# A hybrid recurrent and attention layer on 8 cores: six first projection groups side by side, the first gate block one slot later, three features first in the up projection, the last down tile in halves

## The chip, the cores and the metric

The kernel runs on one Trainium2 chip, on all 8 cores. Each core computes one sample of the batch of 8 from start to end, with no exchange between cores. The metric is the device time of the slowest core in microseconds, the median of three runs. TensorE is called PE here, VectorE DVE, ScalarE ACT, GpSimd POOL, SyncE SP, as in the profile.

## What is computed

```python
def reference(x, c, ...):                                   # x (8, 2048, 1024), c (8, 1024)
    mod = silu(c) @ ada_w + ada_b                           # sh1, sc1, g1, sh2, sc2, g2
    h = modulate(rmsnorm(x, norm1_g), sh1, sc1)             # y * (1 + sc1) + sh1
    xr, gr, q, k, v = split(h @ w_in)                       # 512 columns each
    y_rnn = rg_lru_group(xr, gr, ...)                       # conv of 4 taps, two gates, a scan, gelu(gr)
    y_att = chunk_attention_group(q, k, v, rel_bias)        # 8 heads of 64, chunks of 64, 8 chunks back
    x = x + g1 * (concat(y_rnn, y_att) @ w_out)
    h = modulate(rmsnorm(x, norm2_g), sh2, sc2)
    up = causal_dwconv(h @ w_up, ffn_conv_w, ffn_conv_b)    # 2 x 2816 columns, conv of 3 taps
    ug, uv = split(up)
    x = x + g2 * ((silu(ug) * uv) @ w_down)
    return rmsnorm(x, final_g)
```

## The kernel before

Everything lies feature-major: a tile has 128 features on the partitions and 512 tokens along them, so a sample is 4 token tiles t of 8 feature pieces kc. Matmuls are bf16, 128 by 128 weights by 512 tokens. Every engine has a written-out program, and waits on counting semaphores (`item`, `modd`, `gprod`, `dacc` and so on). There is no scheduler: tables at the top of the file (L79 to L222) say what each engine does in each slot.

**First stretch.** POOL's queue loads, in this order, x of tile 0, the modulation weights of the scale (`mods` 4 to 7, L475), `w_q` (L476), `w_k` (L477) and x of tile 1. PE sums the squares of tile 0 (L700), makes the four scale pieces with one-column matmuls (`first_modulation`, L703, matmuls L581), and then works through the list `PRE`: q and k of tile 0 (a "group" is 8 matmuls over kc into one bank, L595), the sum of tile 1's squares (`sum1`, L604), q of tile 1 with the four groups side by side over kc (`wide`, L633, matmuls L639), k of tile 1, the shift's pieces, v (L600). ACT evicts the groups q0, q2, k0, k2 (L823), DVE the others; ACT also squares tile 1 (L866), right behind the eviction of k0, and makes the root (L1001, L1003) from the sum. The normalised input `xn` of tile 1 comes from DVE (L1046).

**Slots.** 56 slots of attention follow. In slot s PE makes the scores of batch s (L663), one item out of `SLOT_ITEMS`, the values of batch s-1 (`values`, L682 and, for the denominators, L684), and the other items of the slot. Ahead of the values ACT makes the exponentials into `pb` (L927), DVE multiplies the near blocks by a table (L1210), and POOL clears a corner of each `pb` (L506). Behind the slots of `GATE_AFTER` stands a gate block: group gr0, two gate products (L694), gr1, gr2, two gate products, gr3; ACT evicts the gates with tanh (L957, L958) and uses PSUM banks that the next scores need. The recurrent branch's convolution on DVE (L1099, L1102, L1107, from the table of taps), the scans (L1166), the y product on POOL (L513) and the squares of tiles 2 and 3 on POOL (L496, table `SQUARES`) are set by slot too. SP loads x of tiles 2 and 3 (L392), POOL's queue issues the later modulation weights (L469), and an item "mod" makes one piece of them on PE.

**Up projection.** A unit is one feature piece f, one half hf of the tokens (1024) and one part (gate or value): 16 matmuls (L758), into one of three pairs of banks. ACT evicts it (L977) and takes the silu of the gate part (L986); DVE adds two taps (L1234, L1238); POOL multiplies both parts (`gate_product`, L565, multiplication L572). The order of units is `UNITS`: features in pairs, for each pair hf 0 and then hf 1, each piece's weights (`uring`) staying for both. The second norm's last two tiles are made while this begins: DVE's product (`norm2_product`, L1257, L1264), then ACT's shift (`norm2_shift`, L1012, L1015), 8 for each tile, of which ten shifts and eight products stand behind unit 0.

**Down projection.** 32 tiles of 22 matmuls (L775). For each: the residual on DVE (L1251), the square on ACT (L993), its sum on PE (`norm3_sum`, L781, L789); for eight of them the root (L1020, L1022), then the product on DVE (L1270) and the store by SP (L435).

```python
            if n == 0:                                      # ACT, up projection, L979 to L983
                norm2_root(act, h, 3, POST[-1])
                h.preload_act_table_set(T_SILU)
                for i in range(22, 32):
                    if i >= 22:
                        norm2_shift(act, h, i)
```

## Time and profile before

| | |
|---|---|
| median of three runs | 869.57 us (869.38 to 871.84) |
| the profiled execution's own time | 871.45 us |
| its span, core 2, the slowest | 869.7 us |
| spans of the 8 cores | 857.9 to 869.7 us |
| PE busy | 774.4 us, 89% of the span |
| DVE, ACT, POOL busy | 61%, 48%, 28% |
| mean granted clock of core 2 | 0.974 |
| chain that ended last | PE 74%, DVE 7%, DMA 7%, ACT 6% |

All times below are on core 2, in us from its span's start. In a row of the timeline the first number is the start of a run of equal instructions, the second its length, and the bracket at the end the idle time of the engine just before it and what ended that. `PEclk` is the granted clock as a share of full speed. A row of part 5 of the page gives busy time and mean ns of one, then the idle time before.

### The profile page before, as it was taken

Reading aid. Unit: us, or ns where it says so; the run is one execution under the profiler, and the core shown is the slowest. Engines: PE = TensorE matmul, PEld = TensorE weight load, DVE = VectorE, ACT = ScalarE, POOL = GpSimd, SP = SyncE. Lnnn points to the kernel's source line nnn. Section 1 sums busy time; section 2 is a strip of 40 time slices with the busy share of each in tenths; the row PEclk is TensorE's granted clock in tenths of the full one; section 3 lists DMA queues with packets and bytes.
Section 4 is the critical chain, followed back from the end, with each engine's and each line's share of the span. In section 5 each row is a group of like instructions: output and inputs, shape, how many; then the busy total and the mean of one; then the engine's idle time right before and its main releaser. Section 6 shows DMA issues by size and latency. Waiting matters only on the chain.

```text
span 869.7 us, 12871 instructions; the slowest of 8 cores (857.9 to 869.7 us)
## 1 busy us (share of the span) xinstructions
PE 774.4 (89%) x4248; PEld 347.1 (40%) x4328; DVE 533.9 (61%) x716; ACT 420.1 (48%) x541; POOL 247.5 (28%) x263
## 2 busy tenths in 40 slices
PE   2499798599898797797999999999999999999994
PEld 0244344234333333342444444444444444444442
DVE  1345647638737759767888888878888741223224
ACT  4135688378578475457544554454455431111111
POOL 4001401611301449521555444444443320000000
PEclk9999899899899999998999999999999999999998
DMA  9999806214813274491453354311331330043323
...
DMA packets 34336, 81.47 MB, mean 94 GB/s; under 512 B 3808, under 2 KB 3936, under 8 KB 32480
## 3 DMA queue, kind: packets, MB, share of 16 engines
...
HBM read 101.34 MB, written 16.78 MB: 136 GB/s over the span
## 4 chain that ended last, share of the span: by engine, by line
PE 74%; DVE 7%; DMA 7%; ACT 6%; issue 5%; POOL 1%; DVEq 0%; ACTq 0%; another core or an unknown queue 0%; SPq 0%; POOLq 0%
PE psum L758 34%; PE psum L775 17%; PE psum L595 8%; PE psum L626 4%; DMA w_q<-w_in 3%; PE psum L600 3%; DMA xt<-x_in 2%; PE psum L682 1%; PE psum L663 1%; ACT pb L927 1%; DMA mods<-ada_w 1%; DVE ntmp L1264 1%; PE psum L684 1%; DVE t_B L1166 1%; DVE pb L1210 1%
## 5 line engine op out<-in xcount | busy, mean ns | idle before, releaser
L758 PE MATMUL psum<-h,uring 128*128 128x512 bf16 x1380 | 305.2, 381 | 7.9 <-DVE cacc L1238 6.5
L758 PEld LDWEIGHTS psum<-h,uring 128*128 128x128 bf16 x1408 | 138.2, 98 | 174.6 <-issue 10.0
L775 PE MATMUL psum<-gbuf,wdn 128*128 128x512 bf16 x689 | 156.1, 379 | 0.7
L1234 DVE SCALAR_TENSOR_TENSOR cacc<-psum,prm,cacc 128x1023 f32<-128x1023 f32 x88 | 112.8, 1281 | 52.1 <-ACT cacc L977 51.9
L977 ACT ACTIVATE cacc<-psum,prm 128x1024 f32<-128x1024 f32 x88 | 105.8, 1204 | 74.3 <-PE psum L758 74.3
L572 POOL TENSOR_TENSOR gbuf<-cacc,cacc 128x1024 bf16<-128x1024 f32 x44 | 103.9, 2360 | 119.3 <-DVE cacc L1238 74.4
L1238 DVE SCALAR_TENSOR_TENSOR cacc<-psum,prm,cacc 128x1022 f32<-128x1022 f32 x88 | 112.5, 1278 | 4.6
L775 PEld LDWEIGHTS psum<-gbuf,wdn 128*128 128x128 bf16 x704 | 68.9, 98 | 83.1
L1251 DVE SCALAR_TENSOR_TENSOR xd<-psum,prm,xd 128x512 f32<-128x512 f32 x32 | 24.0, 751 | 116.6 <-PE psum L775 113.1
L993 ACT ACTIVATE sq<-xd 128x512 bf16<-128x512 f32 x32 | 20.2, 630 | 132.6 <-DVE xd L1251 132.6
L927 ACT ACTIVATE pb<-psum 128x2048 bf16<-128x2048 f32 (+3 forms) x48 | 59.1, 1230 | 43.3 <-PE psum L663 43.3
L626 PE MATMUL psum<-y,wo 128*128 128x512 bf16 x247 | 58.2, 380 | 1.7 <-DVE x2r L1137 0.7
L682 PE MATMUL psum<-pb,vt 128*64 128x512 bf16 (+3 forms) x224 | 34.1, 316 | 25.0 <-DVE pb L1210 13.9
L1210 DVE TENSOR_TENSOR pb<-pb,etab 128x512 bf16<-128x512 bf16 (+1 forms) x76 | 41.1, 561 | 22.4 <-ACT pb L927 12.2
L986 ACT ACTIVATE cacc<-cacc 128x1024 f32<-128x1024 f32 x44 | 46.4, 1056 | 9.2 <-DVE cacc L1241 6.6
L459 POOL DMA_DIRECT2D uring<-w_up x44 | 25.2, 576 | 80.0 <-PE psum L758 70.8
L506 POOL MEMSET pb<- 64x128 bf16 x48 | 9.5, 198 | 134.8 <-ACT pb L927 133.4
L973 ACT ACTIVATE prm<-psum 128x2 f32<-128x2 f32 x44 | 7.6, 172 | 66.9 <-PE psum L758 66.9
L1137 DVE SCALAR_TENSOR_TENSOR x2r<-psum,prm,x2r 128x512 f32<-128x512 f32 x32 | 24.4, 762 | 22.7 <-PE psum L626 22.5
L626 PEld LDWEIGHTS psum<-y,wo 128*128 128x128 bf16 x256 | 23.3, 98 | 31.2 <-issue 5.5
L600 PE MATMUL psum<-w_v,xn 128*128 128x512 bf16 x123 | 30.5, 395 | 4.1 <-DVE vt L1076 3.6
L595 PE MATMUL psum<-xn,w_gr 128*128 128x512 bf16 x125 | 33.4, 417 | 0.6 <-issue 0.6
...
## 6 DMA issues: line engine op xcount, KB each, us to landing
...
```

Of the source, the lines that this page charges most:

```text
L572: h.tensor_tensor(gbuf[f][:, half(hf)], cacc[k % 2][:], cacc[2 + k % 2][:], ALU.mult).then_inc(SEM["gprod"], 1)
L595: ins = h.matmul(b, weights[:, kc, i * 128:(i + 1) * 128], xn[t % 2][:, kc, :], start=kc == 0, stop=kc == 7)
L600: ins = h.matmul(b, xn[t % 2][:, kc, i * 128:(i + 1) * 128], w_v[:, kc, :], start=kc == 0, stop=kc == 7)
L626: ins = h.matmul(b, wo[m // 4][:, kc, m % 4 * 128:(m % 4 + 1) * 128], y[t][:, kc, :], start=kc == 0, stop=kc == 7)
L758: ins = h.matmul(bank(b0 + t % 2), uring[k % NU][:, kc, :], h2[t][:, kc, :], start=kc == 0, stop=kc == 7)
L775: ins = h.matmul(bank(DOWN_BANK[n % 4]), wdn[kc][:, m * 128:(m + 1) * 128], gbuf[kc][:, tok(t)], start=kc == 0, stop=kc == NFC - 1)
L927: h.activation(pb[s % 2][:, :, 0:n], psv[:, 0:4, 0:n], AF.Exp, scale=0.125).then_inc(SEM["exp"], 1)
L977: h.activation(cacc[part * 2 + k % 2][:], pu, AF.Identity, bias=p_fcb[:, ci:ci + 1], scale=p_fcw[:, ci * 3 + 2:ci * 3 + 3]).then_inc(SEM[" ...
L986: h.activation(cacc[k % 2][:], cacc[k % 2][:], AF.Silu).then_inc(SEM["silu"], 1)
L1210: h.tensor_tensor(p, p, etab[:, 2 * c:2 * c + 2, e0:e0 + w], ALU.mult).then_inc(SEM["near"], 1)
L1234: h.scalar_tensor_tensor(ca[:, 1:1024], pu[:, 0:1023], w1, ca[:, 1:1024], ALU.mult, ALU.add).then_inc(SEM["conv2"], 1)
L1238: h.scalar_tensor_tensor(ca[:, 2:1024], pu[:, 0:1022], w0, ca[:, 2:1024], ALU.mult, ALU.add).then_inc(SEM["conv2"], 1)
```

## The change

Six parts, called A to F:

A. POOL's queue issues `w_q` and `w_k` before `mods` 4 to 7. PE takes the six groups q0 to q3, k0 and k1 of tile 0 (`FIRST`) side by side over kc: two kc of all six behind each of the second, third and fourth scale pieces, the last two kc at the end (`side_by_side`). The scale pieces use banks 5 and 4, since the six groups hold six others. `wide` becomes `SECOND` in the same helper.

B. The first gate block stands behind slot 5, not 4; items xr0 and xr1 of tile 1, the taps of the convolution and the first recurrent steps move with it. At all four gate blocks PE makes the values of the slot ahead before the next scores.

C. POOL's squares of tile 3 stand in slots 14 to 17, not 13 to 16.

D. One item "mod" moves from slot 30 to slot 33.

E. `UNITS` begins with two groups of three features, then pairs. The ten shifts stand behind units 0 to 4, two behind each, and the eight products behind units 0 to 3. Of the gate products only the last feature's waits for the last shift.

F. The last token tile of the down projection is 16 units of 256 tokens (first the 8 left halves, then the 8 right), each with its own residual, square, sum, product and store, the root once for each half.

```diff
+FIRST = [("q", i, 0) for i in range(4)] + [("k", 0, 0), ("k", 1, 0)]
+SECOND = [("q", i, 1) for i in range(4)]
...
-GATE_AFTER = {4: 0, 19: 1, 31: 2, 43: 3}
+GATE_AFTER = {5: 0, 19: 1, 31: 2, 43: 3}
...
-MOD_BANKS = (0, 1, 2, 3, 5, 4, 5, 4)
+MOD_BANKS = (5, 4, 5, 4, 5, 4, 5, 4)
...
-for a_, slots_ in enumerate(((2, 2, 3, 3), (10, 13, 15, 17), (22, 24, 26, 29), (35, 37, 39, 41))):
+for a_, slots_ in enumerate(((2, 3, 3, 4), (10, 13, 15, 17), (22, 24, 26, 29), (35, 37, 39, 41))):
...
-SQUARES = {3: (2, (0, 1, 2)), 4: (2, (3, 4, 5)), 5: (2, (6, 7)), 13: (3, (0, 1)), 14: (3, (2, 3)), 15: (3, (4, 5)), 16: (3, (6, 7))}
+SQUARES = {3: (2, (0, 1, 2)), 4: (2, (3, 4, 5)), 5: (2, (6, 7)), 14: (3, (0, 1)), 15: (3, (2, 3)), 16: (3, (4, 5)), 17: (3, (6, 7))}
...
-UNITS = [(f, hf, part) for f0 in range(0, NFC, 2) for hf in range(2) for f in (f0, f0 + 1) for part in range(2)]
+GROUPS = [(0, 1, 2), (3, 4, 5)] + [(f, f + 1) for f in range(6, NFC, 2)]
+UNITS = [(f, hf, part) for fs in GROUPS for hf in range(2) for f in fs for part in range(2)]
...
+DOWN = [(t, m, 0, 512) for t in range(3) for m in range(8)] + [(3, m, c, 256) for c in (0, 256) for m in range(8)]
...
+        h.dma_start(out=w_q[:], in_=w_in[2]).then_inc(SEM["d_q"], 16)
+        h.dma_start(out=w_k[:], in_=w_in[3]).then_inc(SEM["d_k"], 16)
         for i in range(4, 8):
             h.dma_start(out=mods[i][:], in_=ada_w[i]).then_inc(SEM["d_m%d" % i], 16)
-        h.dma_start(out=w_q[:], in_=w_in[2]).then_inc(SEM["d_q"], 16)
-        h.dma_start(out=w_k[:], in_=w_in[3]).then_inc(SEM["d_k"], 16)
...
+        if f == NFC - 1:
+            pool.wait_ge(*shifted(31))
         h.tensor_tensor(gbuf[f][:, half(hf)], cacc[k % 2][:], cacc[2 + k % 2][:], ALU.mult).then_inc(SEM["gprod"], 1)
...
+        def side_by_side(groups, kc):
+            for it in groups:
+                kind, i, t = it
+                pe.wait_ge("d_" + kind, 16)
+                pe.wait_ge(*xn_done(t, kc))
+                weights = w_q if kind == "q" else w_k
+                ins = h.matmul(bank(item_bank(it)), weights[:, kc, i * 128:(i + 1) * 128], xn[t][:, kc, :], start=kc == 0, stop=kc == 7)
+                if kc == 7:
+                    ins.then_inc(SEM["item"], 1)
...
+        for n in range(4):
+            first_modulation(n)
+            if n:
+                side_by_side(FIRST, 2 * n - 2)
+                side_by_side(FIRST, 2 * n - 1)
+        side_by_side(FIRST, 6)
+        side_by_side(FIRST, 7)
+        for it in PRE[len(FIRST):]:
+            if it == SECOND[0]:
+                for q in FIRST[:4]:
+                    pe.wait_ge(*left(q))
+                for kc in range(8):
+                    side_by_side(SECOND, kc)
+            elif it not in SECOND:
                 item(it)
...
+            if s - 1 in GATE_AFTER:
+                values(s - 1)
             scores(s)
             for it in SLOT_ITEMS[s][:1]:
                 item(it)
-            if s:
+            if s and s - 1 not in GATE_AFTER:
                 values(s - 1)
...
-                for i in range(22, 32):
-                    if i >= 22:
-                        norm2_shift(act, h, i)
             if part == 1:
                 act.wait_ge("conv2", CONV[n - 1])
                 h.activation(cacc[k % 2][:], cacc[k % 2][:], AF.Silu).then_inc(SEM["silu"], 1)
+            if n < 5:
+                for i in (22 + 2 * n, 23 + 2 * n):
+                    norm2_shift(act, h, i)
...
+            if n < 4:
+                for i in (24 + 2 * n, 25 + 2 * n):
                     norm2_product(dve, h, i)
...
-                ins = h.matmul(bank(DOWN_BANK[n % 4]), wdn[kc][:, m * 128:(m + 1) * 128], gbuf[kc][:, tok(t)], start=kc == 0, stop=kc == NFC - 1)
+                ins = h.matmul(bank(DOWN_BANK[g % 4], w), wdn[kc][:, m * 128:(m + 1) * 128], gbuf[kc][:, t * 512 + c:t * 512 + c + w], start=kc == 0, stop=kc == NFC - 1)
...
+    def norm3_root(act, h, u):
+        _, _, c, w = DOWN[8 * u]
+        r = rstd[:, c:c + w]
+        act.wait_ge("fss", 8 * u + 8)
+        act.wait_ge("fin", 8 * min(u, 3))
+        h.activation(r, bank(4 + u % 2, w), AF.Ln, bias=EPS, scale=1.0 / D).then_inc(SEM["rstd3"], 1)
+        act.wait_ge("rstd3", 2 * u + 1)
+        h.activation(r, r, AF.Exp, scale=-0.5).then_inc(SEM["rstd3"], 1)
```

**PE, the first groups.** `xn_57` and `xn_58` are the normalised inputs of tiles 0 and 1, `mods_81` to `mods_84` the weights of the scale's pieces. Before:

```order
L581 MATMUL psum<-c_bf,mods_81 128x1 x16
L581 MATMUL psum<-c_bf,mods_82 128x1 x16
L581 MATMUL psum<-c_bf,mods_83 128x1 x16
L581 MATMUL psum<-c_bf,mods_84 128x1 x16
L595 MATMUL psum<-xn_57,w_q 128x512 x32
L595 MATMUL psum<-xn_57,w_k 128x512 x24
L604 MATMUL psum<-sq,ones_bf 128x512 x8
L595 MATMUL psum<-xn_57,w_k 128x512 x8
```

After:

```order
L596 MATMUL psum<-c_bf,mods_83 128x1 x16
L655 MATMUL psum<-xn_57,w_q 128x512 x4
L655 MATMUL psum<-xn_57,w_k 128x512 x2
L655 MATMUL psum<-xn_57,w_q 128x512 x4
L655 MATMUL psum<-xn_57,w_k 128x512 x2
L596 MATMUL psum<-c_bf,mods_84 128x1 x16
L655 MATMUL psum<-xn_57,w_q 128x512 x4
...
L655 MATMUL psum<-xn_57,w_k 128x512 x2
L610 MATMUL psum<-xn_57,w_k 128x512 x8
L619 MATMUL psum<-sq,ones_bf 128x512 x8
L610 MATMUL psum<-xn_57,w_k 128x512 x8
```

Before, all four pieces come ahead of the first group; now the groups stand between the pieces, and all six end together.

**POOL, slots 12 to 17.** `pb_85` and `pb_86` are the two buffers of probabilities, taken in turn; `sq` are the squares of tile 3. Before:

```order
L506 MEMSET pb_86 64x2x64
L496 TENSOR_TENSOR sq<-xt 128x512 x2
L513 TENSOR_TENSOR y_73<-y_73,t_B 128x512
L506 MEMSET pb_85 64x2x64
L496 TENSOR_TENSOR sq<-xt 128x512 x2
L513 TENSOR_TENSOR y_73<-y_73,t_B 128x512
L506 MEMSET pb_86 64x2x64
```

After:

```order
L519 MEMSET pb_86 64x2x64
L526 TENSOR_TENSOR y_73<-y_73,t_B 128x512
L519 MEMSET pb_85 64x2x64
L509 TENSOR_TENSOR sq<-xt 128x512 x2
L526 TENSOR_TENSOR y_73<-y_73,t_B 128x512
L519 MEMSET pb_86 64x2x64
L509 TENSOR_TENSOR sq<-xt 128x512 x2
```

One y product and one corner now stand ahead of the first two squares.

**ACT, the begin of the up projection.** `cacc0` and `cacc2` are the buffers of feature 0's gate and value part, `h2_3` is the second norm's output for tile 3. Before:

```order
L977 ACTIVATE cacc0_135<-psum,prm_43 128x1024
L1008 ACTIVATE rstd_95<-psum 128x512
L1010 ACTIVATE rstd_95<-rstd_95 128x512
L980 ACT_TABLE_LOAD
L1015 ACTIVATE h2_2_127<-ntmp0_123,prm_43 128x512
L1015 ACTIVATE h2_2_127<-ntmp1_124,prm_43 128x512
L1015 ACTIVATE h2_3_128<-ntmp0_123,prm_43 128x512
...
L1015 ACTIVATE h2_3_128<-ntmp1_124,prm_43 128x512
L973 ACTIVATE prm_43<-psum 128x2
L977 ACTIVATE cacc2_137<-psum,prm_43 128x1024
```

After:

```order
L1007 ACT_TABLE_LOAD
L1042 ACTIVATE h2_2_127<-ntmp0_123,prm_43 128x512
L1042 ACTIVATE h2_2_127<-ntmp1_124,prm_43 128x512
L1000 ACTIVATE prm_43<-psum 128x2
L1004 ACTIVATE cacc2_137<-psum,prm_43 128x1024
L1010 ACTIVATE cacc0_135<-cacc0_135 128x1024
L1042 ACTIVATE h2_3_128<-ntmp0_123,prm_43 128x512
L1042 ACTIVATE h2_3_128<-ntmp1_124,prm_43 128x512
L1000 ACTIVATE prm_43<-psum 128x2
L1004 ACTIVATE cacc1_136<-psum,prm_43 128x1024
```

Unit 1's eviction stood behind ten shifts, and now stands behind two; a third feature's units come before the other half of the tokens.

## Rows read from the trace of the kernel before

**Rows 1.** Spans and granted clock by core.

```profile
core 2: 869.7 us, clock 0.974
```

**Rows 2.** The page, part 5: weight loads of the down projection, convolution of the up projection.

```profile
L775 PEld LDWEIGHTS psum<-gbuf,wdn 128*128 128x128 bf16 x704 | 68.9, 98 | 83.1
L1234 DVE SCALAR_TENSOR_TENSOR cacc<-psum,prm,cacc 128x1023 f32<-128x1023 f32 x88 | 112.8, 1281 | 52.1 <-ACT cacc L977 51.9
```

**Rows 3.** Windows: stretch, PE, PEld, DVE, ACT, POOL busy (instructions), PEclk, DMA share, GB/s.

```profile
404.00:412.00 8.00, 5.07 (x13) 1.86 (x14) 7.51 (x6) 4.22 (x6) 2.35 (x1) 0.57 0.00 0
412.00:600.00 188.00, 187.05 (x854) 85.24 (x871) 156.65 (x164) 94.64 (x109) 88.28 (x71) 1.00 0.39 62
```

**Rows 4.** Timeline of PE, first stretch: start, length, what, idle before.

```profile
27.03 0.57 PE L581 MATMUL psum<-c_bf,mods 128*128 128x1 bf16 x16 [2.96 <-DMA mods<-ada_w]
33.83 7.99 PE L595 MATMUL psum<-xn,w_q 128*128 128x512 bf16 x31 [6.23 <-DMA w_q<-w_in]
...
46.84 2.26 PE L604 MATMUL psum<-sq,ones_bf 128*128 128x512 bf16 x8
...
51.58 7.07 PE L639 MATMUL psum<-xn,w_q 128*128 128x512 bf16 x31 [0.49 <-DVE xn L1046]
...
88.77 0.94 PE L616 MATMUL psum<-sh_bf,w_gr 128*128 128x1 bf16 x32 [0.71 <-DMA w_gr<-w_in]
```

**Rows 5.** Timeline of ACT, first stretch: the squares of tile 1.

```profile
44.14 4.43 ACT L866 ACTIVATE sq<-xt 128x512 bf16<-128x512 f32 x8
```

**Rows 6.** Timeline of PE around the first gate block.

```profile
103.97 0.30 PE L682 MATMUL psum<-pb,vt 128*64 128x256 bf16 x2 [3.27 <-DVE pb L1210]
104.08 0.30 PE L684 MATMUL psum<-pb,ones_bf 128*64 128x256 bf16 x2
...
115.82 0.34 PE L663 MATMUL psum<-qt,kt 64*128 64x256 bf16 x4 [0.94 <-ACT t_C L958]
```

**Rows 7.** Timelines of POOL, PE and DVE, slots 12 to 17.

```profile
157.87 3.08 POOL L496 TENSOR_TENSOR sq<-xt 128x512 bf16<-128x512 f32 x2 [7.75 <-DMA xt<-x_in]
...
169.58 1.15 POOL L513 TENSOR_TENSOR y<-y,t_B 128x512 bf16<-128x512 bf16 x1
...
162.36 0.43 PE L682 MATMUL psum<-pb,vt 128*64 128x256 bf16 x2 [6.03 <-POOL pb L506]
...
172.56 3.51 PE L600 MATMUL psum<-w_v,xn 128*128 128x512 bf16 x8 [2.62 <-DVE vt L1076]
...
166.53 4.69 DVE L1210 TENSOR_TENSOR pb<-pb,etab 128x512 bf16<-128x512 bf16 x2 [6.47 <-ACT pb L927]
```

**Rows 8.** Timelines of POOL, DVE and PE around slot 30.

```profile
224.70 0.59 POOL L469 DMA_DIRECT2D mods<-ada_w  x1
...
230.84 1.38 DVE L1210 TENSOR_TENSOR pb<-pb,etab 128x512 bf16<-128x512 bf16 x1
...
234.26 0.56 PE L581 MATMUL psum<-c_bf,mods 128*128 128x1 bf16 x16 [2.94 <-DMA mods<-ada_w]
...
241.05 3.62 PE L595 MATMUL psum<-xn,w_gr 128*128 128x512 bf16 x16
```

**Rows 9.** Timelines of ACT and PE, begin of the up projection.

```profile
394.07 1.52 ACT L1015 ACTIVATE h<-ntmp,prm 128x512 bf16<-128x512 f32 x2
...
402.71 1.19 ACT L977 ACTIVATE cacc<-psum,prm 128x1024 f32<-128x1024 f32 x1
...
406.93 13.24 PE L758 MATMUL psum<-h,uring 128*128 128x512 bf16 x49 [6.47 <-DVE cacc L1238]
```

**Rows 10.** Timelines of PE, DVE and ACT, end of the kernel.

```profile
848.00 4.91 PE L775 MATMUL psum<-gbuf,wdn 128*128 128x512 bf16 x22
...
858.05 0.75 DVE L1251 SCALAR_TENSOR_TENSOR xd<-psum,prm,xd 128x512 f32<-128x512 f32 x1 [3.56 <-PE psum L775]
...
861.74 5.39 DVE L1270 SCALAR_TENSOR_TENSOR xd<-xd,prm,rstd 128x512 f32<-128x512 f32 x8 [1.62 <-ACT rstd L1022]
...
860.25 0.60 ACT L1020 ACTIVATE rstd<-psum 128x512 f32<-128x512 f32 x1 [0.67 <-DVE xd L1270]
```

More of the change, by code:

```diff
@@ L91 @@
     FILL[8 + s_] += kinds
[L92 to L93 removed]
+for s_, kinds in enumerate((("xr3", "q0"), ("q1", "mod"), ("q2",), ("q3", "mod"), ("k0", "k1"), ("k2", "mod"), ("k3",), (),
+                            ("v0", "v1", "mod"), ("v2", "v3", "mod"), ("xr0",), ("xr1",), ("xr2",), ("xr3",), (), ("out",))):
     FILL[24 + s_] += kinds
@@ L431, in sync_program @@
                 load_x2(n)
-        for n in range(32):
-            t, m = divmod(n, 8)
-            sp.wait_ge("fin", n + 1)
-            h.dma_start(out=out[t, :, tok(m)], in_=xd[n % 16][:]).then_inc(SEM["d_s_%d" % (n % 16)], 16)
-            if 2 <= n < 18:
-                sp.wait_ge("d_s_%d" % (n - 2), 48)
-                load_x2(n - 2 + 16)
+        for g, (t, m, c, w) in enumerate(DOWN):
+            n = 8 * t + m
+            sp.wait_ge("fin", g + 1)
+            h.dma_start(out=out[t, :, m * 512 + c:m * 512 + c + w], in_=xd[n % 16][:, c:c + w]).then_inc(SEM["d_s_%d" % (n % 16)], 16)
+            if 2 <= g < 18:
+                sp.wait_ge("d_s_%d" % (g - 2), 48)
+                load_x2(g - 2 + 16)
         for i in range(16):
-            sp.wait_ge("d_s_%d" % i, 64)
+            sp.wait_ge("d_s_%d" % i, 64 if i < 8 else 80)
     def last_unit(hf):
@@ L631, in item @@
             ins.then_inc(SEM["item"], 1)
-        def wide():
-            pe.wait_ge("modd", 4)
-            pe.wait_ge("d_q", 16)
-            for kc in range(8):
-                pe.wait_ge(*xn_done(1, kc))
-                for it in WIDE:
-                    ins = h.matmul(bank(item_bank(it)), w_q[:, kc, it[1] * 128:(it[1] + 1) * 128], xn[1][:, kc, :], start=kc == 0, stop=kc == 7)
-                    if kc == 7:
-                        ins.then_inc(SEM["item"], 1)
+        def side_by_side(groups, kc):
[7 more added lines that the diff above has]
+                    ins.then_inc(SEM["item"], 1)
         def scores(s):
@@ L645, in scores @@
             if s == 0:
-                for it in WIDE:
+                for it in SECOND:
                     pe.wait_ge(*left(it))
@@ L765, in tensor_program @@
         pe.wait_ge("rstd2", 8)
-        for n in range(32):
-            t, m = divmod(n, 8)
-            if n >= 4:
-                pe.wait_ge("dacc", n - 3)
-            elif n == 2:
+        for g, (t, m, c, w) in enumerate(DOWN):
+            if g >= 4:
+                pe.wait_ge("dacc", g - 3)
+            elif g == 2:
                 pe.wait_ge("cact", CACT[85])
```

106 lines of the change are left out of this document (47 added, 59 removed).

## The prediction

> **What bounds the kernel now.** I read the spans first: core 2 is the slowest, at 0.974 of the full clock [rows 1], so the sum is made on it. The chain of the page gives PE 74% of the span, and PE is busy 89%. The next view is the table of windows. In the up projection PE is busy 187.05 of 188 us at full clock, DVE 156.65, ACT 94.64 [rows 3]: nothing can be won there but at the edges. It makes 871 weight loads there, one for each matmul: a pitch of 188/871 = 0.216 us, which is 512 columns at 2.4 GHz and a little. The down projection goes at the same pitch: 22 matmuls in 4.91 us, 22 x 0.216 = 4.75 and what the last one lasts beyond its pitch [rows 10]. So a change can win only where PE stands still or runs at the low clock. The timelines of PE then give the places where it stands: for scale weights and for `w_q` until 33.83 [rows 4], 3.27 and 0.94 around the first gate block [rows 6], 6.03 and 2.62 in slots 12 to 17 [rows 7], 2.94 in slot 30 [rows 8], 6.47 at the begin of the up projection [rows 9], and 11 us of tail [rows 10]. The change touches each. The terms are worked out one by one; minus is time won.
>
> **A, first stretch: +2.3.** PE had the last scale weights at 27.03 and `w_q` at 33.83, 6.8 us for one more load in POOL's queue [rows 4]. With `w_q` and `w_k` ahead, two such loads, each scale piece comes some 13 us later, the last at about 27.0 + 13.0 = 40.0. Behind it stand the last products into `xn` (about 1 us) and four kc of six groups, 24 x 0.216 = 5.2 us, so the six groups end at 46.2 at best, and at 48 if the first of them run at the low clock (before, 31 matmuls took 7.99 us, 0.26 each [rows 4]). Before, k2 was done and the sum began at 46.84; so the six groups are about as late as they were, and k2 comes behind. PE's own work is thus no gain. What decides is ACT: the squares of tile 1 stand behind the eviction of k0 in its program, and began at 44.14 [rows 5]. All six groups now end together, so k0 is evicted at 46.4 or later, the squares begin at 46.9 to 48.4, and the chain squares (4.43), sum, root, `xn` takes what it took, 51.58 - 44.14 = 7.44 us [rows 4, 5]. The second groups begin at 54.3 to 55.8; I take 54.6, +3.0. Of this 0.7 comes back, as the wait for `w_gr` (0.71 [rows 4]) is a wait for a load that no longer is late. Between +1.6 and +3.8.
>
> **B, gate blocks: 0.** The 3.27 us at 103.97 [rows 6] were values behind a near product, which DVE had put behind two convolutions. One slot later the same near product comes ahead of its values in time, but batch 4's stands behind the two moved convolutions, and the tanh evictions hold the banks as they did. So a stall of the same size stands one slot on, and ACT has the exponential of slot 4 to do besides: I take +0.7. At the three other blocks PE stands for about as long as the 0.94 of [rows 6] until ACT has left the gate banks; values like those at 103.97, begun 0.11 apart [rows 6], now stand ahead and fill some 0.25 of each: -0.75. Together 0, between -3.3 (the stall goes) and +1.7.
>
> **C, squares of tile 3: -1.6.** POOL stood until x of tile 3 came at 157.87. The y product and corner of slot 14 stood behind two squares, so PE waited 6.03 us, until 162.36. Then POOL worked without a break until 170.73; DVE's near product of slot 16, begun at 166.53, took 4.69 us and ended with it, and PE stood again, until 172.56 [rows 7]. In the change this y product and corner don't wait for x. PE passes that slot and stands at the next corner, which is behind two squares again, until the load's end + 4.4, one slot further on. But DVE still meets the row of squares: POOL's run is 1 to 2 us shorter (one y product of 1.15 is out of it), so the item that began 14.7 us behind the load's end begins 11.5 to 13.6 behind it. I take 13.1, -1.6. Ends: nothing of it comes through and another corner waits, +1; all of the 6.03 goes, -6.0. The Trainium skill ("SBUF — State Buffer", "Who interferes with whom") states that of DVE and GpSimd one takes the shared port for a whole instruction and the other blocks. By that rule the near product would slip in behind a single POOL instruction, and this item would come 3 us sooner; the row of 4.69 us shows it held through several of them [rows 7].
>
> **D, the item of slot 30: -4.5.** The load was issued at 224.70 and PE stood for it until 234.26, 2.94 us, and then ran at the low clock: from there to 241.05 are 6.8 us for a piece, scores, values, eight matmuls and four gate products [rows 8], about twice what they take at full clock. Three slots later the load has some 10 us more and is hidden. The values were ready at 230.84 + 1.38 = 232.2 [rows 8], so of the wait 2.2 goes, and of the slow stretch 2.9: 5.1. Ends: 2.2, if the clock falls all the same, and 5.1. I take 4.5, as a part of the stretch may stay slow. The piece itself only moves.
>
> **E, begin of the up projection: -7.3.** ACT came to unit 1's eviction at 402.71, since ten shifts, five pairs from 394.07 on, stood ahead of it; PE stood 6.47 us for the banks until 406.93 [rows 9]. Then the granted clock was 0.57 in 404 to 412: 13 matmuls in 5.07 us, where 5.07/0.216 = 23 go at full clock, so ten, 2.2 us, were lost [rows 3]. Behind the change one pair is done before unit 1: its eviction begins at 394.07 + 1.7 = 395.8, 6.9 us earlier, and the convolution behind it (2 x 1.281 [rows 2]) ends at about 399.6, before PE comes for its banks at 400.5. A unit is 16 x 0.216 = 3.45 us of PE. ACT's share of it is 94.64/188 x 3.45 = 1.74 [rows 3], with a pair of shifts 3.44; DVE's is 2.87, with two products like those of [rows 10], 0.67 each, 4.2. So for four units both are as full as PE or fuller, and I leave three gaps, 1.4 together: -6.5 - 2.2 + 1.4 = -7.3. Ends: -8.7 with no gap, -5.4 with gaps that bring the clock down. Groups of three take all six places of the weights' ring, yet a place is free for five units (17 us) before its next weights are read.
>
> **F, last down tile: -2.6.** 176 matmuls of 512 columns become 352 of 256. If the pitch halves, that is nothing; the pair of 256 columns in 0.11 us (103.97 to 104.08 [rows 6]) gives 352 x 0.11 - 176 x 0.216 = +0.7. I take +0.5. The tail works on 256 columns: DVE's 1023 columns take 1.281 us [rows 2] and 512 take 0.75 [rows 10], 1.04 ns a column, so a half saves 0.27. The eight last products take 5.39 us, 0.674 each, and come to 0.41: -2.1. Residual -0.27, square, Ln and Exp -0.2 each (Ln 0.60 [rows 10]), the sum's matmul -0.11: together -3.1. What is left behind the products, the last store, stays. The stores of the right halves could take up to 1 back.
>
> **The sum.** 2.3 + 0 - 1.6 - 4.5 - 7.3 - 2.6 = -13.7. The profiled execution took 871.45 us (span 869.7); that gives 857.75. The median of the runs is 869.57, 1.9 below it, so the time forecast is 855.9, said as 856.0.
>
> **The rivals.**
>
> *R1, the middle gives nothing.* The slots are a chain of hand-set dates: where the load of slot 30 no longer stops PE, the next exponential or scan may, and C may only move its stall. For it: DVE and ACT stood close to PE in all these rows. Against: 2.9 of D's 5.1 is clock. Time: 856 + 1.6 + 4.5 = 862. Chance 0.20.
>
> *R2, slots 12 to 17 free up.* If tile 3's x comes before PE arrives, C wins the 6.03 and not 1.6: 856 - 4.4, about 851. Speaks for it: A and B make PE later but not SP's load, if that isn't held by them. Against: the load waits for the buffer of tile 2, whose readers are late by the same 3 us. Chance 0.13.
>
> *R3, slower: half-width matmuls don't hide their weights.* A load of weights takes 98 ns [rows 2], a 256-column matmul 108. If load and matmul follow one another in the last tile, 352 x (0.108 + 0.098) = 72.5 us stand for 38.0: 34.5 more and about 890. The whole gain is gone from 13.6/352 = 39 ns more a matmul. Against: 32 one-column matmuls, each with a load of 128 rows, take 0.94 us, 29 ns each [rows 4], and with 512 columns the pitch of 0.216 holds no load at all. Chance 0.03. The Trainium skill ("TensorE: Matmul & The Clock Gate", Part 3, "The mechanism") states that LDWEIGHTS overlaps with matmuls in flight "only when row_grp differs". All matmuls of the down projection use all rows, so by this rule no load is hidden, before or after; the rows of 512 columns do not bear it out.
>
> *No change to speak of*, where stalls only move and A costs its 3.8: 0.03; that and a little slower: 0.01.
>
> **How the numbers follow.** The forecast's own case (853 to 860) has 0.60, R1 0.20, R2 0.13, R3 0.03, the rest 0.04. The range is 848 to 864: it takes R2 with E at its better end (851 - 1.3, and D whole), and R1 with A at +3.8. A measurement of this kernel can tell 0.3%, 2.6 us, from no change; faster by more than that 0.94, within it 0.03, slower 0.03.
>
> **What would show it.** In the profile after: the second groups (q of tile 1) begin at 54 to 56, not 51.6. A stall of 3 to 4 us at the values of slot 4 or 5. A long near product on DVE in slot 16 still, and a PE stall of 4 us at a corner. No wait for modulation weights over 0.5 us from 220 to 250, and full clock there. Units 0 to 11 of the up projection without a gap over 1 us, and the granted clock in the 8 us behind unit 3 over 0.9. 256-column matmuls of the last tile 0.108 to 0.11 us apart, and 8 us, not 11, from PE's last down matmul to the end. Wrong would be: a pitch over 0.13 there (R3 in part), squares of tile 1 that begin before 45 (A's sign), a wait of like size that follows in slots 31 to 34 (R1).

## The result, and the profile after

The changed kernel took 866.71 us (median of 6 runs, 864.51 to 867.62) beside 870.09 of the kernel before: ratio 0.9954, interval 0.9936 to 0.9972, so 4 us faster where 13.6 were forecast; outside the range of 848 to 864. Run again later (e14 below) it was at 1.0004, 0.9977 to 1.0031. Half a per cent or nothing, then. Executions in which one die ran longer at a lower clock are left out of the ratios, and in the traces of e1 and e2, which are of this kind, cores 2 and 3 are the disturbed ones.

The slowest core is another one. Core 2, on which the sum was made, did gain 6.3 us of span [rows 1]:

```profile
core 2: 863.4 us, clock 0.976
...
core 6: 865.2 us, clock 0.977
```

To see where time goes I took from the two traces the start of the first exponential of each slot, of each eviction of the up part, and of each residual of the down part, core by core, after less before. The medians over the eight cores (worked out from the traces):

| start of | after less before, us | the stretch holds | forecast of it |
|---|---|---|---|
| slot 0 | +1.5 | A | +3.0 |
| slot 4 | -0.8 | wait for `w_gr` gone, first values | |
| slot 8 | +7.8 | B | about 0 |
| slot 20 | +5.5 | C | -1.6 |
| slot 29 | +5.1 | gate block 1 | -0.25 |
| slot 36 | +3.2 | D, gate block 2 | -4.75 |
| up unit 0 | +3.9 | gate block 3 | -0.25 |
| up unit 7 | +0.4 | E | -7.3 |
| down tile 23 | +0.4 | nothing | 0 |
| end | -2.6 | F | -2.6 |

Two rows are far off: B lost 8.6 us between slots 4 and 8, and E won 3.5, not 7.3. A third, D, won 1.9 where 4.75 were forecast.

Such a row mixes cores. It is steadier to take the length of a stretch on each core and then the median; this is used for the experiments. And the forecast was made on core 2 alone. There slots 4 to 8 lost 7.6 us, slots 15 to 20 won 6.0, slots 29 to 36 won 4.1, units 0 to 7 won 2.3 and the tail 2.4.

**The stretch of B.** Timeline of PE, core 2, the rows with a wait:

```profile
104.47 0.34 PE L679 MATMUL psum<-qt,kt 64*128 64x256 bf16 x4 [1.18 <-ACT pb L958]
109.50 0.64 PE L698 MATMUL psum<-pb,vt 128*64 128x512 bf16 x2 [4.69 <-DVE y L1174]
121.51 0.55 PE L679 MATMUL psum<-qt,kt 64*128 64x512 bf16 x4 [0.49 <-ACT t_C L985]
129.81 3.40 PE L610 MATMUL psum<-xn,w_xr 128*128 128x512 bf16 x8 [3.28 <-ACT raw L865]
```

9.6 us of waits stand where [rows 6] show 4.2; the waits of 4.69 and of 3.3 to 3.5 are there on all eight cores. What holds the values at 109.50 stands on DVE, same core:

```profile
104.85 0.75 DVE L1129 SCALAR_TENSOR_TENSOR acc<-raw,prm,acc 128x512 f32<-128x512 bf16 x1
105.71 0.75 DVE L1132 SCALAR_TENSOR_TENSOR acc<-raw,prm,acc 128x512 f32<-128x512 bf16 x1
106.93 0.75 DVE L1137 SCALAR_TENSOR_TENSOR xcb<-raw,prm,acc 128x512 bf16<-128x512 bf16 x1 [0.47 <-DVE acc L1132]
107.79 0.17 DVE L1139 COPY raw<-raw 128x3 bf16<-128x3 bf16 x1
107.89 0.76 DVE L1240 TENSOR_TENSOR pb<-pb,etab 128x512 bf16<-128x512 bf16 x2
108.57 0.68 DVE L1174 TENSOR_TENSOR y<-psum,rden 128x512 bf16<-128x512 f32 x1
```

The values need the banks that the normalisation (L1174) empties, and it stands behind the near product and a convolution that runs from 104.85 to 107.96, behind another one. The wait at 129.81 is for a bank of xr that ACT has to empty; ACT had a root, the logarithm and exponential of a denominator and two decays in front of it; the last four instructions:

```profile
126.38 0.58 ACT L911 ACTIVATE rden<-psum 128x512 f32<-128x512 f32 x1
127.05 0.63 ACT L913 ACTIVATE rden<-rden 128x512 f32<-128x512 f32 x1
127.59 1.50 ACT L929 ACTIVATE t_A<-t_A,prm 128x512 f32<-128x512 f32 x2
129.00 0.67 ACT L865 ACTIVATE raw<-psum,prm 128x512 bf16<-128x512 f32 x1
```

Behind both waits the granted clock was down:

```profile
110.00:120.00 10.00, 10.00 (x47) 4.23 (x44) 2.23 (x5) 5.43 (x9) 0.00 (x0) 0.88 0.01 2
128.00:138.00 10.00, 8.19 (x72) 3.63 (x72) 6.17 (x12) 6.53 (x10) 0.20 (x1) 0.83 0.01 2
```

**The stretch of E.** The one long wait is gone (6.47 [rows 9]), but three stand in its place, 4.5 us together, and then the clock falls. Timelines of PE, DVE and POOL, core 2, and behind them the window:

```profile
404.00 3.61 PE L785 MATMUL psum<-h,uring 128*128 128x512 bf16 x16 [1.68 <-DVE cacc L1268]
408.04 1.89 PE L785 MATMUL psum<-h,uring 128*128 128x512 bf16 x8 [0.43 <-DVE cacc L1268]
412.32 12.85 PE L785 MATMUL psum<-h,uring 128*128 128x512 bf16 x51 [2.39 <-ACT h L1042]
...
393.40 1.40 DVE L1295 TENSOR_TENSOR ntmp<-x2r,rstd 128x512 f32<-128x512 f32 x2 [0.67 <-ACT h L1042]
397.84 3.44 DVE L1295 TENSOR_TENSOR ntmp<-x2r,rstd 128x512 f32<-128x512 f32 x2
403.77 1.28 DVE L1295 TENSOR_TENSOR ntmp<-x2r,rstd 128x512 f32<-128x512 f32 x2
407.55 3.43 DVE L1295 TENSOR_TENSOR ntmp<-x2r,rstd 128x512 f32<-128x512 f32 x2
...
398.13 2.60 POOL L587 TENSOR_TENSOR gbuf<-cacc,cacc 128x1024 bf16<-128x1024 f32 x1 [21.52 <-DVE cacc L1268]
407.78 2.66 POOL L587 TENSOR_TENSOR gbuf<-cacc,cacc 128x1024 bf16<-128x1024 f32 x1 [7.05 <-DVE cacc L1268]
```

```profile
412.00:420.00 8.00, 7.68 (x28) 3.16 (x29) 7.04 (x7) 4.14 (x6) 3.08 (x3) 0.79 0.21 34
```

Read the rows of DVE and POOL together: a pair of norm products takes 1.3 to 1.4 us, but 3.4 where a gate product of POOL begins 0.2 to 0.3 us after it. It is so on all eight cores: 16 pairs with a gate product beside them take 3.43 to 3.45, the 16 others 1.28 to 1.40. The first of the pair is through, the second ends only after POOL has ended (400.73 and 401.28; 410.44 and 410.98). Before the change this couldn't happen: the first gate product waited for the last shift, and all products were over by then. The line that part E takes away looked like a mere wait of POOL.

**C and F.** In slots 12 to 17 the waits of 6.03 and 2.62 [rows 7] are now 3.11 and 0.65; and the last tile's units keep half the pitch, 22 half-width matmuls in 2.40 us (852.14 to 854.54), 0.109 each, and eight products of 0.41 behind them where 0.67 stood [rows 10]:

```profile
169.87 0.25 PE L698 MATMUL psum<-pb,vt 128*64 128x128 bf16 x2 [3.11 <-DVE pb L1240]
175.09 1.89 PE L615 MATMUL psum<-w_v,xn 128*128 128x512 bf16 x8 [0.65 <-DVE vt L1106]
...
852.03 2.39 PEld L801 LDWEIGHTS psum<-gbuf,wdn 128*128 128x128 bf16 x22
852.14 2.56 PE L801 MATMUL psum<-gbuf,wdn 128*128 128x256 bf16 x22
854.54 0.27 PE L816 MATMUL psum<-sq,ones_bf 128*128 128x256 bf16 x1
...
857.43 3.25 DVE L1302 SCALAR_TENSOR_TENSOR xd<-xd,prm,rstd 128x256 f32<-128x256 f32 x8 [1.35 <-ACT rstd L1052]
```

### The profile page after: what moved, and what is told of

Its sections match the earlier page's. It is cut to its first block, busy times and chain, and to the rows that moved or that the text cites. A ratio compares the mean times of both kernels' runs of the same rounds, so it can differ in the third digit from the quotient of the medians.

```text
span 865.2 us, 13337 instructions; the slowest of 8 cores (859.2 to 865.2 us)
## 1 busy us (share of the span) xinstructions
PE 775.3 (90%) x4436; PEld 364.7 (42%) x4512; DVE 543.9 (63%) x732; ACT 421.1 (49%) x551; POOL 249.4 (29%) x263
## 4 chain that ended last, share of the span: by engine, by line
PE 75%; DVE 6%; ACT 6%; issue 6%; DMA 5%; POOL 1%; DVEq 0%; ACTq 0%; SPq 0%; POOLq 0%
PE psum L785 33%; PE psum L801 18%; PE psum L610 7%; PE psum L641 5%; DMA mods<-ada_w 3%; PE psum L615 3%; PE psum L655 2%; DMA xt<-x_in 2%; PE psum L698 2%; ACT pb L954 1%; PE psum L679 1%; DVE pb L1240 1%; PE psum L700 1%; DVE ntmp L1295 1%; PE psum L710 1%
## 5 line engine op out<-in xcount | busy, mean ns | idle before, releaser
L801 PE MATMUL psum<-gbuf,wdn 128*128 128x512 bf16 (+1 forms) x869 | 157.3, 336 | 0.6
L801 PEld LDWEIGHTS psum<-gbuf,wdn 128*128 128x128 bf16 x880 | 86.1, 98 | 66.6
L1282 DVE SCALAR_TENSOR_TENSOR xd<-psum,prm,xd 128x512 f32<-128x512 f32 (+1 forms) x40 | 25.7, 644 | 111.6 <-PE psum L801 111.6
L1020 ACT ACTIVATE sq<-xd 128x512 bf16<-128x512 f32 (+1 forms) x40 | 21.8, 545 | 129.8 <-DVE xd L1282 129.8
L698 PE MATMUL psum<-pb,vt 128*64 128x512 bf16 (+3 forms) x224 | 35.1, 326 | 22.7 <-DVE pb L1240 12.6
L1240 DVE TENSOR_TENSOR pb<-pb,etab 128x512 bf16<-128x512 bf16 (+1 forms) x76 | 38.5, 527 | 19.0 <-ACT pb L958 12.7
L610 PE MATMUL psum<-xn,w_xr 128*128 128x512 bf16 x121 | 30.4, 394 | 4.5 <-ACT raw L865 3.5
```

Source lines behind the costliest of these rows:

```text
L610: ins = h.matmul(b, weights[:, kc, i * 128:(i + 1) * 128], xn[t % 2][:, kc, :], start=kc == 0, stop=kc == 7)
L698: h.matmul(psum[heads(e), 4 * 512 + q0:4 * 512 + q0 + n], vt[g // 4 % 3][:, g % 4, hh * 64:(hh + 1) * 64], pb[s % 2][:, 2 * i + e, 0:n], s ...
L801: ins = h.matmul(bank(DOWN_BANK[g % 4], w), wdn[kc][:, m * 128:(m + 1) * 128], gbuf[kc][:, t * 512 + c:t * 512 + c + w], start=kc == 0, st ...
L1240: h.tensor_tensor(p, p, etab[:, 2 * c:2 * c + 2, e0:e0 + w], ALU.mult).then_inc(SEM["near"], 1)
```

## The experiments

The theory that I went in with: two placements, not two missing gains, cost the forecast its 10 us: DVE's and ACT's order around gate block 0, and the meeting of POOL and DVE in the up part. The rivals: the stalls are debts that come due anywhere, and ACT's load is what holds the up part.

Each ratio is to the kernel before, run on the same chip. e1 to e4 shared one chip, e5 to e8 another, e9 to e12 a third, e13 to e15 a fourth; the change ran beside none of the first twelve, so their distance from it is read from stretches first. Two lengths carry most of what follows, medians of the cores in us (worked out from the traces; e1 and e2 without cores 2 and 3):

| kernel | slot 0 to slot 8 | up unit 0 to 7 |
|---|---|---|
| before | 48.4 | 32.9 |
| the change (e14) | 55.0 (54.5) | 30.7 (30.7) |
| e8, decays later | 52.1 | 29.9 |
| e3, decays and convolutions later | 47.9 | 28.7 |
| e1, block behind slot 4 | 45.2 | 30.4 |
| e2, POOL later | 54.5 | 24.7 |
| e4, part E alone | 48.4 | 30.4 |
| e5 (e13), both mends | 45.9 (45.2) | 24.5 (24.5) |
| e11, one meeting | 45.5 | 28.2 |

**e1_gate_early: gate block behind slot 4 again.**

```diff
-GATE_AFTER = {5: 0, 19: 1, 31: 2, 43: 3}
+GATE_AFTER = {4: 0, 19: 1, 31: 2, 43: 3}
...
```

with the items, taps, decays and first recurrent steps of tile 0 as before.

> The changed kernel with part B undone in its tables: gate block behind slot 4, items, taps, first recurrent steps and decays of the first tile as before; values ahead of scores at the gate blocks stay. Theory: the moved block is what costs. Measured on the eight cores at the exponential of slot 8, the change was 2.0 us behind at slot 0 and 7.8 behind at slot 8, so the block costs 5.8; undone, slot 8 is 2 to 3 behind and the kernel 4 to 6 us faster than the change, 861 to 863. Rival: the stall is a debt to ACT and DVE that has to be paid anywhere in slots 3 to 16 (the wait for tile 3's x pays it back), so undoing it moves the time by less than 1.5: 865 to 868.

Measured: 856.57 us, ratio 0.9866 (0.9846 to 0.9887). Slot 8 began 2.9 us earlier than before, where the change was 7.8 late; from slot 0 to slot 8 it is 9.7 us faster than the change, and all six cores that are read take 45.2 to 45.5. The gain over the change, 7.6 us by the two ratios, is larger than the 4 to 6 expected; the rival is refuted.

**e3_b_slots and e8_decays: the block stays behind slot 5, its neighbours move.** e3 moves convolutions and decays, e8 only the decays:

```diff
-for a_, slots_ in enumerate(((6, 6, 7, 8, 9, 11), (20, 21, 22, 23, 25, 27), (32, 33, 34, 35, 36, 38), (44, 45, 46, 47, 48, 50))):
+for a_, slots_ in enumerate(((7, 7, 8, 8, 9, 11), (20, 21, 22, 23, 25, 27), (32, 33, 34, 35, 36, 38), (44, 45, 46, 47, 48, 50))):
...
-for a_, slots_ in enumerate(((2, 3, 3, 4), (10, 13, 15, 17), (22, 24, 26, 29), (35, 37, 39, 41))):
+for a_, slots_ in enumerate(((2, 3, 4, 5), (10, 13, 15, 17), (22, 24, 26, 29), (35, 37, 39, 41))):
```

> The changed kernel with the gate block behind slot 5 kept, but the first tile's third and fourth convolution a slot later (slots 4 and 5) and the decays in slots 7, 7, 8, 8 instead of 6, 6, 7, 8. Theory: of B's loss 4.7 us is the wait for the values of slot 4 (DVE had two convolutions ahead of the normalisation) and 3.5 us the wait for the bank of xr (ACT had two decays ahead of its eviction), each followed by low clock. Then slot 8 comes 3 to 5 us earlier than in the change, and the kernel takes 862 to 864. Rival: the block's place is wrong as such (ACT and DVE are full there), the stalls reappear at the gate block or at the decays, and slot 8 moves by less than 1.

> The changed kernel with the first tile's decays in slots 7, 7, 8, 8, the convolutions left as in the change. Of the two stalls of part B this touches only the second (3.5 us for the bank of xr behind two decays on ACT). Theory: slot 8 comes 3 to 4 us earlier than in the change (which was 8.1 behind the kernel before, 1.5 with both stalls mended), the wait for the values of slot 4 stays at 4.7; the kernel takes 1.5 to 3 us less than the change. Rival: the second stall is a follower of the first, and only the convolutions' place matters: slot 8 moves by less than 1.

Measured: e3 859.91 us, 0.9912 (0.9895 to 0.9930), slot 8 at +0.6; e8 862.38 us, 0.9937 (0.9921 to 0.9953), slot 8 at +3.6. From slot 0 to slot 8 e8 takes 2.9 us less than the change and e3 another 4.2 less. So of the 7.1 us that e3 gives back, the decays hold 2.9 and the convolutions 4.2. (The starts of slot 8 alone would give 4.2 and 3.0, but e8 reached slot 0 1.2 us ahead of the change, which its edit can't have done.) The waits of PE, core 2, first e8, then e3:

```profile
109.08 0.64 PE L698 MATMUL psum<-pb,vt 128*64 128x512 bf16 x2 [4.69 <-DVE y L1174]
...
128.43 1.89 PE L610 MATMUL psum<-xn,w_xr 128*128 128x512 bf16 x8 [1.87 <-ACT raw L865]
```

```profile
105.47 0.64 PE L698 MATMUL psum<-pb,vt 128*64 128x512 bf16 x2 [2.35 <-DVE y L1174]
...
125.68 1.67 PE L610 MATMUL psum<-xn,w_xr 128*128 128x512 bf16 x7 [1.81 <-DVE y L1174]
```

Even so the block behind slot 5 stays 2.7 us worse than behind slot 4 (e1). The two traces say where: on core 1 PE waits 4.9 us in e3 before slot 8 (0.47, 2.35, 0.48, 1.59), and from 100 to 110 the granted clock is 0.83; in e1 it waits 3.6 us (2.47, 0.53, 0.63), at full clock until 130. So some 1.3 us are waits and the rest is clock. Of e8's 2.9 us only 1.5 show in its ratio beside the change's; those two ratios are not of one chip.

**e2_pool_later: POOL's first two gate products wait for DVE's products.**

```diff
         if f == NFC - 1:
             pool.wait_ge(*shifted(31))
+        if k < 2:
+            pool.wait_ge("hn", 28 + 4 * k)
```

> The changed kernel, with POOL's first two gate products waiting until DVE has made the norm products of units 1 and 3. Theory: the up part's begin gained 2.8 and not 7.3 because POOL's gate product and DVE's pair of norm products (3.43 us where a pair alone takes 1.40) stop one another. Then each pair is 1.4 again, the gaps of PE behind the third unit (1.7, 0.4, 2.4) fall below 1, the low clock of 412 to 420 (0.79) is gone, and the kernel is 3 to 4.5 us faster than the change: 862 to 864. Rival: ACT with two shifts in a unit is what holds PE, and POOL only gets later: the gaps stay, 866 to 868.

Measured: ratio 0.9908 (0.9887 to 0.9929). Unit 0 to unit 7 takes 24.7 us on every core, 8.2 less than before, where the change takes 2.2 less. By the ratios it is 4.0 us faster than the change, as expected. Core 0 of this run, DVE, POOL and PE:

```profile
395.00 1.28 DVE L1297 TENSOR_TENSOR ntmp<-x2r,rstd 128x512 f32<-128x512 f32 x2
...
398.78 1.28 DVE L1297 TENSOR_TENSOR ntmp<-x2r,rstd 128x512 f32<-128x512 f32 x2
...
402.56 1.28 DVE L1297 TENSOR_TENSOR ntmp<-x2r,rstd 128x512 f32<-128x512 f32 x2
...
396.44 2.37 POOL L589 TENSOR_TENSOR gbuf<-cacc,cacc 128x1024 bf16<-128x1024 f32 x1 [22.66 <-DVE ntmp L1297]
403.99 2.36 POOL L589 TENSOR_TENSOR gbuf<-cacc,cacc 128x1024 bf16<-128x1024 f32 x1 [5.18 <-DVE ntmp L1297]
...
383.79 20.99 PE L787 MATMUL psum<-h,uring 128*128 128x512 bf16 x96
405.17 20.02 PE L787 MATMUL psum<-h,uring 128*128 128x512 bf16 x92 [0.39 <-ACT h L1044]
```

No pair is over 1.40 on any core, and one wait of 0.39 is left of three. ACT has all its shifts where it had them, so the rival (ACT) is refuted.

**e11_pool_one: one meeting put back.** The wait only for `k < 1`, on top of both mends (e5 below).

> e5_both with only POOL's first gate product waiting for DVE's norm products; the second may run beside the products of tile 3's last two pieces, as in the change. Theory: each meeting of a gate product and a pair of norm products costs DVE 2.1 us (3.43 against 1.28 to 1.40), so one meeting is back: one pair of 3.4 us on DVE, a gap of about 2 us on PE behind the fifth or sixth unit, with some low clock behind it, and half of what the mend won, 2 to 2.7 us, is lost: ratio 0.982 to 0.983. Rival: the second meeting falls into slack and costs nothing, 0.980.

Measured: 0.9864 (0.9838 to 0.9889). Unit 0 to unit 7 takes 24.5 us on every core of e5, and here 26.6 on three cores and 28.2 to 28.3 on five: one meeting costs 2.1 us on the ones and 3.6 to 3.7 on the others, where I had expected 2 to 2.7. Core 2, timelines of DVE, POOL and PE, then the window:

```profile
399.45 3.44 DVE L1297 TENSOR_TENSOR ntmp<-x2r,rstd 128x512 f32<-128x512 f32 x2
...
399.68 2.66 POOL L589 TENSOR_TENSOR gbuf<-cacc,cacc 128x1024 bf16<-128x1024 f32 x1 [3.98 <-DVE cacc L1270]
...
403.94 16.42 PE L787 MATMUL psum<-h,uring 128*128 128x512 bf16 x68 [2.27 <-ACT h L1044]
```

```profile
400.00:408.00 8.00, 5.73 (x20) 2.14 (x19) 7.79 (x6) 4.28 (x6) 2.38 (x2) 0.79 0.00 1
```

On core 3 PE waits the same 2.27 us and the clock stays full; its window around the wait:

```profile
392.00:400.00 8.00, 5.73 (x28) 2.42 (x26) 7.79 (x7) 4.12 (x5) 2.73 (x3) 1.00 0.16 25
```

In 5.73 us of busy time core 2 makes 20 matmuls, and core 3 makes 28. So the meeting is a wait of 2.27 us, and where the clock falls behind it 1.6 us more. What decides whether it falls these two traces don't show. Both meetings together, in the change, cost 6.2 us on five cores and 4.5 on three, on all eight cores of e14 6.2.

**e4_only_e: part E on the kernel before.**

> The kernel before with part E alone (groups of three features, norm shifts and products spread, gate product without the wait). Theory: E alone gives what it gave inside the change, 2.8 us from unit 0 to unit 12 on the mean of the cores: 866.5 to 867.5. The forecast's term was 7.3, which would be 862.5. Rival: E's gain depends on the state in which the up part begins, and is near 5.

Measured: 864.24 us, 0.9957 (0.9941 to 0.9973); unit 0 to unit 7 takes 30.4 us on five cores and 28.7 to 28.8 on three, 2.5 less than before on the median. E alone is worth 3.7 us, between the 2.8 of the theory and the 5 of the rival; the trace has both meetings in it, 3.43 to 3.44 us each.

**e5_both: both mends.** The edits of e1 and e2.

> The changed kernel with both mends: gate block behind slot 4 again (as in e1_gate_early) and POOL's first two gate products behind DVE's norm products (as in e2_pool_later). The two places lie 280 us apart, so the theory says that they add: ratio 0.9866 + 0.9908 - 0.9954 = 0.982, some 15.6 us under the kernel before. Rival: the later place has slack that the earlier mend uses up, or the state of the clock at the begin of the up part differs, and the ratio is 0.985 or more.

Measured: 849.94 us, 0.9797 (0.9777 to 0.9816). They add; e13, the same kernel on another chip, has the 0.982 that was expected.

**e6_no_a: e5 without part A.** Loads, scale pieces and groups of tile 0 in the order before.

> e5_both with part A undone as well: modulation weights before w_q and w_k, four scale pieces and then the groups one by one, only q of tile 1 side by side. Theory: A is a loss, since ACT's squares of tile 1 come later (2.4 to 3.1 us at slot 0 against e4_only_e on the same chip, of which about 1 is given back by slot 4): this kernel is 1 to 2.5 us faster than e5_both, slot 0 some 2.5 us earlier. Rival: loads absorb it (w_gr, x of tile 3), the time is the same within 1 us.

Measured: 851.03 us, 0.9807 (0.9787 to 0.9826), no difference that can be told. At slot 0 e6 is 2.6 us ahead of e5, at slot 8 0.5. What A loses, and it does lose it, is given back by slot 8, and A as a whole wins nothing that can be told. My expectation of 1 to 2.5 us was wrong.

**e7_sq_ahead: e5 with half of ACT's squares of tile 1 ahead of the evictions.**

```diff
+        squares1(0)
         for it in PRE:
             beside(it)
-            if it in (("k", 0, 0), ("k", 1, 0)):
+            if it == ("k", 0, 0):
+                squares1(1)
```

> e5_both with ACT's squares of the first half of tile 1 ahead of all evictions, and those of the second half behind k0's eviction alone. Theory: ACT stood idle for 2.9 us ahead of the evictions of the six groups, and four squares (2.1 us) fit in there, so sum, root and the second groups come 2 us earlier, at 53 and not 55; the kernel is 1 to 2 us faster than e5_both. Rival: x of tile 1 lands only at about 44, the squares then hold up the evictions, and nothing or less than 0.5 us comes of it.

Measured: 850.22 us, 0.9798 (0.9779 to 0.9818): nothing. The first four squares did run early (from 42.1 on, median of the cores, so x had landed), but the second groups began at 53.2 against 53.8 in e5, and not 2 us earlier: on core 2 PE then stood 0.79 us for an eviction of k behind the other squares. Of the 0.4 us at slot 0, 0.2 are left at slot 8.

**e9_no_d, e10_no_c, e12_values_behind: e5 with one small part undone each.**

> e5_both with part D undone: the modulation piece back in slot 30. Theory: the wait for the piece's weights was 2.3 to 2.9 us on core 2 and the low clock behind it belonged to one execution; e4_only_e, without D, ran from slot 29 to slot 32 in 2.1 us less than the first profile of before on the median core, nearly as much as e5_both (2.6). So D is worth 0.5 to 2 us: ratio 0.980 to 0.982. Rival (the forecast): D is worth 4.5, ratio 0.985.

> e5_both with part C undone: POOL's squares of tile 3 in slots 13 to 16. Theory (the forecast's): C is worth 1.6, seen between slots 15 and 20; ratio 0.9815. Rival: the load of tile 3's x alone decides, POOL's row of squares holds DVE all the same, and C is worth less than 0.5; or, the other way, it takes the whole 6.0 us wait away and the ratio is 0.986.

> e5_both with the values at the gate blocks behind the scores again, as in the kernel before. Theory: PE stands 0.9 us for ACT at each of four gate blocks when the scores come first, and the values fill 0.3 of that each; worth 0.75 to 1.5 in all, ratio 0.981. Rival: the values are waited for later anyway (DVE's normalisation sets the pace there) and nothing is lost: 0.980.

Measured: 0.9852 (0.9828 to 0.9877), 0.9837 (0.9817 to 0.9856), 0.9852 (0.9830 to 0.9873). These ran on another chip than e5. Set against its ratio the three would be worth 13 us together, which the next three runs don't bear out. So e5, the change and a kernel with all three parts undone went on one chip.

**e13_both_again, e14_change_again, e15_no_cdv.**

> The same kernel as e5_both, on the chip of e14 and e15, as their reference. Expected 0.980 to 0.983 of the kernel before. If the chip matters more than the parts, it comes out at 0.985 as the last four did, and their differences from e5_both on the other chip prove nothing.

> The change itself, on the same chip as e13. Theory: the two mends (gate block, POOL's gate products) are worth 13 to 14 us together, so this is at 0.994 to 0.997 where e13 is at 0.980 to 0.982.

> e5_both with parts C and D undone and the values behind the scores at the gate blocks. Theory by stretches of e9, e10 and e12: C 1.6, D 1.4, values 1.0, together 4.0 us or 0.0046 over e13. By the forecast's terms (1.6, 4.5, 0.75) 6.9 us or 0.008. Rival: their stalls run into one another, and together they are worth 2 or less.

Measured: e13 851.94 us, 0.9822 (0.9801 to 0.9844); e14 867.61 us, 1.0004 (0.9977 to 1.0031); e15 856.62 us, 0.9879 (0.9857 to 0.9901). One of the eight runs in e14's ratio took 876.31 us, the others 865.5 to 868.6; without it the ratio is 0.9989. Of the runs that the ratios count the medians are 851.8 (e13), 866.4 (e14) and 856.6 (e15). So the two mends are worth 14.6 us on one chip, a little more than the 13 to 14 expected, and C, D and the values together 4.9, between the 4.0 of the theory and the forecast's 6.9.

The shares are less sure. By stretches (median of the cores, with the part and without it):

- Values first: in the stretch of gate block 1, slots 20 to 29, every core (but cores 2 and 3 of e2) takes 31.70 us with the values first and 32.15 without (before, e4, e12, e15): 0.45. At block 0, slots 0 to 8, the fastest core takes 46.22 in e12 and e15 and 45.23 to 45.25 in e5, e9, e10, e11 and e13: 1.0. Slots 43 to 47, with block 3, take 26.7 in e12 and 25.5 to 26.1 in e9 to e11 on the same chip. Nothing at block 2. About 2 in all.
- C, slots 15 to 20: without it 35.1 (e10) and 33.3 (e15), with it 32.3 to 33.4 in e5 to e13. Between 0 and 3.
- D, slots 29 to 36: without it 38.0 (before, e9) but 36.5 to 36.7 (e15, e4), with it 36.5 to 36.8 in every run. Between 0 and 1.5.

## Why the prediction was wrong, by its steps

**What bounds the kernel** held: where time was won or lost above, PE stood still or ran at the low clock, and from up unit 7 to down tile 23 the change took the same 395.05 us as the kernel before.

**A, +2.3.** The chain was right: the scale comes late, all groups end together, ACT's squares begin late (`w_q`'s second groups at 54.43 against 51.58 [rows 4]; 54.3 to 55.8 was said):

```profile
47.15 4.27 ACT L893 ACTIVATE sq<-xt 128x512 bf16<-128x512 f32 x8
...
54.43 7.07 PE L655 MATMUL psum<-xn,w_q 128*128 128x512 bf16 x32 [0.49 <-DVE xn L1076]
```

But I let it run on to the end. It is 2.6 us at slot 0, 0.5 at slot 8 and none in the time (e6): it is taken up before slot 8, by which of the waits there I haven't shown. Not only the wait of [rows 4] was cover, as the step said.

**B, 0: the first step that failed.** I wrote that a stall of the same size stands one slot on, and one does, but larger (4.69 for 3.27). The step then left out what else had been moved past ACT and DVE: a decay pair put in front of an eviction that PE waits for (3.28 us), the exponential at 1.18 us, and two falls of the clock. The end that I gave the range, +1.7, was the extra work, not a place in ACT's queue. Against the block behind slot 4 the move costs 9.7 us from slot 0 to slot 8 (e1), of which the decays are 2.9, the convolutions 4.2 (e3, e8) and the block's place 2.7. The term stood at 0, with +1.7 as its worst end.

**C, -1.6,** came out in size on the median core (1.7 from slot 15 to 20), and that is luck. The term was worked out on core 2, and there the stretch won 6.0, the end that R2 had: core 2 had the longest such stretch of all cores before, 38.3 us against a median of 34.0. The near product of slot 16, which I expected to stay long, took 1.58 us and not 4.69. The Trainium skill ("SBUF — State Buffer", "Who interferes with whom") would let the near product in behind one instruction of POOL. In the kernel after, the pair begun at 172.16 had one y product of POOL beside it, from 171.80 for 1.46 us, and no second one behind that, so it doesn't test the rule; the 4.69 of [rows 7], held through several, remains unexplained by it.

**D, -4.5,** held on the core from which it was taken (4.1 us from slot 29 to 36 on core 2), but not as a price of the kernel: the median core won 1.4, and in e4 and e15 no more than 0.1 was to be won. The wait is real on all cores of e9 (0.2 to 2.7 us), and the low clock behind it isn't that one execution's: it fell on the four cores that waited 1.9 us and more and not on those that waited 1.2 and less. Core 4, the wait and the window behind it:

```profile
226.02 0.54 PE L598 MATMUL psum<-c_bf,mods 128*128 128x1 bf16 x16 [1.90 <-DMA mods<-ada_w]
```

```profile
228.00:236.00 8.00, 8.00 (x32) 3.42 (x31) 2.13 (x5) 5.21 (x8) 1.31 (x1) 0.82 0.17 34
```

So the step took the price of the longest waits for that of all cores. Nor is the wait quite gone: I had said none over 0.5 us, and in the change the piece ahead of the moved one waits 1.17 on core 2:

```profile
229.83 0.54 PE L596 MATMUL psum<-c_bf,mods 128*128 128x1 bf16 x16 [1.17 <-DMA mods<-ada_w]
```

**Values first, -0.75,** was too small: 0.45 and not 0.25 at block 1, about 0.8 at block 3, nothing at block 2, and about 1.0 at block 0, for which the step counted nothing.

**E, -7.3: the second step that failed.** The wait and the clock that it counted were there to be won: with the meetings taken away the stretch gives 8.2 and 8.4 us (e2, e5), near the end of 8.7 that stood for no gap. With them it gave 2.2. What the step left out was a row of DVE in the change, where two products stand beside a gate product of POOL that before waited. The trace of before had the sign of it: DVE's near product of 4.69 us beside POOL's squares [rows 7], which I used for C and not for E. The same section of the Trainium skill says that such a DVE instruction and one of POOL shut one another out, each for the whole instruction. Here the trace agrees, with 3.43 to 3.45 us against 1.28 to 1.40 on every core. Read as a rule about the change, it would have given two meetings x 2.1 us and the clock behind them; 6.2 was lost.

**F, -2.6,** was right in its parts, 3.0 in the change. The third rival fell: half-width matmuls follow one another by 0.109 us, each with a weight load of its own (22 loads in 2.39 us beside 22 matmuls), so the loads stay hidden. By the Trainium skill's sentence on row groups ("TensorE: Matmul & The Clock Gate", Part 3, "The mechanism") they would not; the trace does not agree.

**The rivals.** R1 gave the middle part nothing; in fact slots 4 to 8 lost 8.6 us, a place that R1 didn't name. None of my cases had the middle part as a loss. 0.06 for no change and slower together was too small for a change that touches seven tables, and the upper end of the range, 864, was R1 with A's worst end: it took B at 0, and even B's own worst end of +1.7 is far from what it cost.

**A version better than both** came out: e5 (e13), 0.9797 and 0.9822 of the kernel before on two chips. It is the change with the gate block back behind slot 4 and one wait for POOL.
